# A depthwise convolution as matmuls: tap matrices of 128 by 128 exchanged for tap matrices of 64 by 64 in the four quarters of TensorE

**Profile.** One profiled execution on the slowest core, in us unless ns is written; L12 is line 12 of the kernel. 1 busy time (PEld: TensorE's weight loads), 2 busy tenths in 40 slices (PEclk: granted clock), 3 DMA queues, 4 the chain that ended last, 5 costly groups with the idle time before them and its releaser, 6 DMA issues.

```text
span 1563.5 us, 29282 instructions; the slowest of 8 cores (1555.6 to 1563.5 us)
## 1 busy us (share of the span) xinstructions
PE 1447.0 (93%) x9562; PEld 763.9 (49%) x9718; DVE 824.9 (53%) x1474; ACT 640.2 (41%) x1134; POOL 571.0 (37%) x574
## 2 busy tenths in 40 slices
PE   4699989989999989999899899799999999999997
PEld 2355445445644544444444565354555455444443
DVE  3557676565653544444455357764665245434345
ACT  4222457463745454242443123676646124302102
POOL 4566556352253211111126476565515431000002
PEclk9799999999999999999999999999999999999999
DMA  9765794667689999998868455624356274644513
GB/s 192 169 118 104 110 193 91 142 147 148 153 161 210 211 195 183 169 168 159 161 150 185 120 111 93 130 47 68 55 95 116 48 143 73 102 67 69 79 30 115
DMA packets 175097, 198.63 MB, mean 127 GB/s; under 512 B 12078, under 2 KB 156718, under 8 KB 174778
## 3 DMA queue, kind: packets, MB, share of 16 engines
q0 software_dynamic: 96704, 106.31, 46.4%
q1 hardware_dynamic: 78250, 90.45, 19.5%
HBM read 265.68 MB, written 39.31 MB: 195 GB/s over the span
## 4 chain that ended last, share of the span: by engine, by line
PE 80%; DMA 5%; issue 5%; ACT 5%; DVE 3%; POOL 2%; DVEq 0%; ACTq 0%; POOLq 0%; SPq 0%
PE ps L498 66%; PE ps L786 4%; DMA wbuf<-w_in 3%; PE ps L601 1%; DMA xin<-xp 1%; PE ps L613 1%; PE ps L1044 1%; PE ps L1019 1%; DMA xts<-xsm 1%; ACT zp L1381 1%; ACT v_bf L1389 1%; DVE td L1782 1%; PE ps L904 1%; POOL qT L2328 1%; PE ps L509 1%
## 5 line engine op out<-in xcount | busy, mean ns | idle before, releaser
L498 PE MATMUL ps<-actT,wbuf 128*128 128x512 bf16 x2236 | 510.6, 383 | 18.6 <-DMA wbuf<-w_in 4.9
L498 PEld LDWEIGHTS ps<-actT,wbuf 128*128 128x128 bf16 x2304 | 223.1, 99 | 280.1 <-issue 30.8
L498 PE MATMUL ps<-wbuf,actT 128*128 128x512 bf16 x1477 | 345.3, 382 | 9.0 <-ACT zTs L1547 1.6
L498 PE MATMUL ps<-wbuf,rT 128*128 128x512 bf16 x997 | 227.3, 383 | 1.9 <-issue 0.3
L498 PEld LDWEIGHTS ps<-wbuf,actT 128*128 128x128 bf16 x1536 | 146.4, 98 | 169.1 <-issue 13.5
L2155 DVE SCALAR_TENSOR_TENSOR rT<-ps,ta 128x512 bf16<-128x512 f32 x128 | 88.3, 691 | 145.1 <-ACT ta L1587 143.8
L1587 ACT ACTIVATE ta<-ps 128x512 f32<-128x512 f32 x128 | 76.3, 597 | 207.6 <-PE ps L498 207.6
L498 PEld LDWEIGHTS ps<-wbuf,rT 128*128 128x128 bf16 x1024 | 98.5, 98 | 117.9 <-issue 6.8
L2295 POOL TENSOR_TENSOR Ab<-wtab,chant 128x1152 bf16<-128x1152 bf16 x64 | 133.4, 2118 | 50.2 <-PE ps L786 42.8
L2175 DVE TENSOR_TENSOR merged<-ps,merged 128x512 f32<-128x512 f32 x128 | 88.0, 690 | 109.7 <-PE ps L498 108.7
L1782 DVE TENSOR_TENSOR td<-ps,cs 128x512 f32<-128x512 f32 x128 | 79.7, 684 | 33.3 <-PE ps L498 20.0
(11 more groups left out here) (255 smaller groups left out, 2027.2 us busy)
## 6 DMA issues: line engine op xcount, KB each, us to landing
wbuf<-w_in POOLq DMA_DIRECT2D x38, 1024.0 KB, 12.8
S32s<-sret SPq DMA_DIRECT2D x32, 512.0 KB, 8.7
srs<-S32s SPq DMA_DIRECT2D x32, 512.0 KB, 6.6
wbuf<-w_up POOLq DMA_DIRECT2D x16, 1024.0 KB, 14.2
wbuf<-w_dn POOLq DMA_DIRECT2D x16, 1024.0 KB, 10.9
Kb<-ck POOLq DMA_DIRECT2D x16, 512.0 KB, 11.4
Vb<-cv POOLq DMA_DIRECT2D x16, 512.0 KB, 11.4
yp<-merged SPq DMA_DIRECT2D x16, 512.0 KB, 2.9
```

The source lines that it names most:

```text
L498: ins = pe.matmul(out, lhsT(kc), rhs(kc), start=kc == 0, stop=kc == 7)
```

**Timings so far.**

| what | value |
|---|---|
| time, median of 3 runs | 1563.59 us (1563.26 to 1567.17) |
| the profiled execution's own time | 1565.0 us |
| its span, slowest core | 1563.5 us (the cores: 1555.6 to 1563.5) |
| TensorE matmul busy | 1447.0 us, 93% |
| weight loads | 763.9 us, 49% |
| VectorE busy | 824.9 us, 53% |
| ScalarE busy | 640.2 us, 41% |
| GpSimd busy | 571.0 us, 37% |
| share of the chain that ended last | TensorE 80%, DMA 5%, issue 5%, ScalarE 5%, VectorE 3% |

**Reference program.**

```python
def _conformer_conv(glu_in, conv_buf, conv_w, conv_b, ln_g, ln_b, w_conv_out):
    a, gt = jnp.split(glu_in, 2, axis=-1)
    u = a * jax.nn.sigmoid(gt)
    ext = jnp.concatenate([conv_buf.astype(u.dtype), u], axis=1)
    y = lax.conv_general_dilated(ext, conv_w[:, None, :].astype(u.dtype), (1,), 'VALID',
                                 dimension_numbers=('NWC', 'WIO', 'NWC'),
                                 feature_group_count=D_CONV) + conv_b
    y = _standardize(y) * ln_g.astype(jnp.float32) + ln_b.astype(jnp.float32)
    y = jax.nn.silu(y).astype(glu_in.dtype) @ w_conv_out
    return y, ext[:, -(CONV_WIDTH - 1):]
```

**Modification.** PH goes from 4 to 8 phases. A group is 16 channels by 8 phases on 128 partitions, and the 64 groups have 5 tap matrices each. Of each, only the blocks that join 8 channels to themselves are kept: a matmul takes rows 0 to 63 or 64 to 127 and writes partitions 0 to 63 or 64 to 127, with 128 columns. Two groups go in turn through the four quarters. The samples' matmuls are cut in the same way, with 32 output columns. GpSimd builds a turn's matrices in one instruction; the table of taps has 5120 bytes a partition in place of 2304 and is loaded again for tile 1. The tokens of each chunk of 128 are kept in order of phase (the input, the rotary tables, the retention mask and the output are permuted to fit). `up` is loaded by one DMA in runs of 128 tokens, `zp` is stored by four and `zc` loaded by two. Swish takes 64 instructions of 128 columns a tile in place of 32 of 256. What follows is the core of the diff; bookkeeping of tile places, constants and the samples' LayerNorm is left out.

```diff
 HD = 256
 NMEM = 256
 CW = 31
-PH = 4
-NG = 32
-MT = 9
+PH = 8
+CG = 16
+NG = 64
+MT = 5
+HL = MT - 1
+GS = 8
+QL = 4
+TW = GS * MT * PH
 NP = NT // PH
 PAST = 16384
...
-    scr_z = nc.dram_tensor("scr_z", [8, 128, PH, NP], BF16, kind="Internal").ap()
+    scr_z = nc.dram_tensor("scr_z", [8, 2, 2, 4, 2, 8, QL, NP], BF16, kind="Internal").ap()
...
         def s_conv_turn():
 
             pe.wait_ge(x9ld.s, x9ld.at("all"))
-            pe.wait_ge(x9z.s, x9z.at())
             for q in range(4):
                 key = ("s", "X9", q)
                 b, s, v = bank(key, a_out, *key)
                 if v:
                     pe.wait_ge(s, v)
-                for gi in range(8):
-                    g = 8 * q + gi
-                    for r in range(PH):
-                        ins = pe.transpose(PSB[b][32 * r:32 * r + 32, C(gi)], X9[:, r, 32 * g:32 * g + 32], ident_b)
+                for gi in range(16):
+                    ins = pe.transpose(PSB[b][:, 64 * gi:64 * gi + 64], X9[0:64, 16 * q + gi, :], ident_b[0:64, 0:64])
                 ins.then_inc(mm.s, mm.hit(*key))
             key = ("s", "X1")
             b, s, v = bank(key, a_out, *key)
             if v:
                 pe.wait_ge(s, v)
-            pe.wait_ge(x1ld.s, x1ld.at("all"))
+            pe.wait_ge(x1g.s, x1g.at("all"))
             for g in range(NG):
-                for r in range(PH):
-                    ins = pe.transpose(PSB[b][32 * r:32 * r + 32, g * SB:(g + 1) * SB], X1[0:SB, r, 32 * g:32 * g + 32],
-                                       ident_b[0:SB, 0:SB])
+                ins = pe.transpose(PSB[b][:, g * SB:(g + 1) * SB], X9[64:64 + SB, g, :], ident_b[64:64 + SB, 64:64 + SB])
             ins.then_inc(mm.s, mm.hit(*key))
 
         def s_conv(cc):
             if cc == 0:
-                s, v = fixed_bank(CT, ("s", "cv"), d_out, "s", "y")
-                if v:
-                    pe.wait_ge(s, v)
+                for k, b in enumerate(CTS):
+                    s, v = fixed_bank(b, ("s", "cv", k), d_out, "s", "y")
+                    if v:
+                        pe.wait_ge(s, v)
                 pe.wait_ge(a_out.s, a_out.at("s", "X1"))
-            for gi in range(4):
-                g = 4 * cc + gi
+            for bb in range(2):
+                cols = slice((2 * cc + bb) * SB, (2 * cc + bb + 1) * SB)
                 for m in range(MT):
-                    pe.matmul(PS[CT][:, g * SB:(g + 1) * SB], Ab[cc % 2][:, gi, m, :],
-                              ext[:, g, m * SB:(m + 1) * SB] if m < 8 else extn[:, g, :], start=m == 0, stop=m == MT - 1)
+                    for jj in range(4):
+                        for k in range(2):
+                            half, gi = slice(64 * k, 64 * k + 64), 4 * bb + jj
+                            g = GS * cc + gi
+                            pe.matmul(PS[CTS[k]][32 * jj:32 * jj + 32, cols], Ab[cc % 2][half, gi, m, 0:32],
+                                      ext[half, g, m * SB:(m + 1) * SB] if m < HL else extn[half, g, :],
+                                      start=m == 0, stop=m == MT - 1)
...
-                for gp in range(2):
-                    key = P + ("cv", cc, gp)
-                    b, s, v = bank(key, d_out, *P, "accQ", cc, gp)
+                bs = []
+                for k in range(2):
+                    b, s, v = bank(P + ("cv", cc, k), d_out, *P, "accQ", cc, k)
+                    bs.append(b)
                     if v:
                         pe.wait_ge(s, v)
-                    for gi in range(2):
-                        for m in range(MT):
-                            ins = pe.matmul(PS[b][:, gi * NP:(gi + 1) * NP], a[:, 2 * gp + gi, m, :],
-                                            us_[:, 2 * gp + gi, m:m + NP], start=m == 0, stop=m == MT - 1)
-                    ins.then_inc(mm.s, mm.hit(*key))
+                for gb in range(4):
+                    for m in range(MT):
+                        for k, j in ((0, 0), (1, 1), (0, 1), (1, 0)):
+                            rows, outs, g = slice(64 * k, 64 * k + 64), slice(64 * j, 64 * j + 64), 2 * gb + j
+                            ins = pe.matmul(PS[bs[k]][outs, gb * NP:(gb + 1) * NP], a[rows, g, m, :],
+                                            us_[rows, g, m:m + NP], start=m == 0, stop=m == MT - 1)
+                            if gb == 3 and m == MT - 1 and (k, j) == (0, 1):
+                                ins.then_inc(mm.s, mm.hit(*P, "cv", cc, 0))
+                ins.then_inc(mm.s, mm.hit(*P, "cv", cc, 1))
...
-                for g in (2 * i, 2 * i + 1):
+                for g in range(4 * i, 4 * i + 4):
                     ins = act.activation(zp[:, g, 0:NP], yv[:, g, :], AF.Silu, scale=cvp[:, 1, g:g + 1], bias=cvp[:, 2, g:g + 1])
...
-                    for gi in range(2):
-                        bias = cvp[:, 0, 4 * cc + 2 * gp + gi:4 * cc + 2 * gp + gi + 1]
-                        if (cc, gp) == (0, 0):
-                            ins = dve.tensor_scalar(accS[:, gi, :], ps[:, gi * NP:(gi + 1) * NP], bias, None, ALU.add)
-                        else:
-                            if gi == 0:
-                                dve.wait_ge(d_out.s, d_out.at(*P, "accS", *((cc, 0) if gp else (cc - 1, 1))))
-                            ins = dve.scalar_tensor_tensor(accS[:, gi, :], ps[:, gi * NP:(gi + 1) * NP], bias, accS[:, gi, :],
-                                                           ALU.add, ALU.add)
+                    if (cc, gp) == (0, 0):
+                        dve.wait_ge(d_norm.s, d_norm.at("bias sums"))
+                        ins = dve.tensor_tensor(accS, ps.rearrange("p (a b) -> p a b", a=4),
+                                                sml[:, 44:48].unsqueeze(2).broadcast_to([128, 4, NP]), ALU.add)
+                    else:
+                        dve.wait_ge(d_out.s, d_out.at(*P, "accS", *((cc, 0) if gp else (cc - 1, 1))))
+                        ins = dve.tensor_tensor(flat(accS), ps, flat(accS), ALU.add)
                     ins.then_inc(d_out.s, d_out.hit(*P, "accS", cc, gp))
...
+        def taps_load(u):
+            for i, sl in enumerate((slice(0, 2), slice(2, 8))):
+                pool.dma_start(out=wtab[:, sl, :], in_=taps[:, sl, :]).then_inc(tapld[i].s, tapld[i].hit(u))
 
         def tap_matrices(u, cc):
 
-            for gi in range(4):
-                g = 4 * cc + gi
-                ins = pool.tensor_tensor(Ab[cc % 2][:, gi].rearrange("p m (c k) -> p (m c) k", k=32),
-                                         wtab[:, g, :].unsqueeze(2).broadcast_to([128, MT * PH, 32]),
-                                         chant.unsqueeze(1).broadcast_to([128, MT * PH, 32]), ALU.mult)
-            ins.then_inc(p_tap.s, p_tap.hit("p", u, "A", cc))
+            pool.wait_ge(tapld[min(cc // 2, 1)].s, tapld[min(cc // 2, 1)].at(u))
+            pool.tensor_tensor(Ab[cc % 2].rearrange("p g m (h c l) -> p (g m h) c l", h=2, l=QL),
+                               wtab[:, cc, :].rearrange("p (a l) -> p a l", l=QL).unsqueeze(2).broadcast_to(
+                                   [128, 2 * GS * MT, 8, QL]),
+                               chant.unsqueeze(1).unsqueeze(3).broadcast_to([128, 2 * GS * MT, 8, QL]),
+                               ALU.mult).then_inc(p_tap.s, p_tap.hit("p", u, "A", cc))
 
...
                 pool.wait_ge(mm.s, mm.at("s", "pv", SB - 1))
+                taps_load(1)
                 tap_matrices(1, 0)
                 tap_matrices(1, 1)
 
...
-                for r in range(PH):
-                    sp.dma_start(out=up[s][32 * r:32 * r + 32, :, 8:8 + NP],
-                                 in_=scr_u[cc, :, r, :].rearrange("(g p) n -> p g n", g=4)).then_inc(
-                        upld[s].s, upld[s].hit(u, cc))
+                sp.dma_start(out=up[s][:, :, HL:HL + NP], in_=by_phase(scr_u[cc])).then_inc(upld[s].s, upld[s].hit(u, cc))
...
-                sp.dma_start(out=scr_z[kc], in_=zp[:, 4 * kc:4 * kc + 4, 0:NP]).then_inc(zst[kc % 2].s, zst[kc % 2].hit(u, kc))
+                for j in range(2):
+                    for h in range(2):
+                        sp.dma_start(out=scr_z[kc, h, :, :, j].rearrange("k b c q n -> (c q) (k b) n"),
+                                     in_=zp[64 * j + 32 * h:64 * j + 32 * h + 32, GS * kc:GS * kc + GS, 0:NP]).then_inc(
+                            zst[kc % 2].s, zst[kc % 2].hit(u, kc))
...
-                for g in range(4):
-                    sp.dma_start(out=(zc[kc] if kc < 7 else zc7[u])[32 * g:32 * g + 32, :, :],
-                                 in_=scr_z[kc, :, g, :].rearrange("(c p) n -> p c n", c=PH)).then_inc(
+                for h in range(2):
+                    sp.dma_start(out=(zc[kc] if kc < 7 else zc7[u])[:, QL * h:QL * h + QL, :],
+                                 in_=scr_z[kc, h].rearrange("k b j c q n -> (k b j c) q n")).then_inc(
...
-    taps = np.zeros((PH, 32, NG, MT, PH), f32)
+    taps = np.zeros((CG, PH, 8, GS, MT, PH), f32)
     for r in range(PH):
         for m in range(MT):
```

(95 more changed lines are left out.)

138 lines of the change are left out of this document (80 added, 58 removed).

**Outcome.** Change in run time: +1.6%.

The changed kernel took 1589.87 us as the median of four runs (1587.38 to 1653.33) against 1565.3 us before: a ratio of 1.0155, with a 95% interval of 1.0136 to 1.0174. It is 24 us slower. Runs with a whole die at a lower clock, as the one at 1653.33, count in the medians of this document and not in its ratios. Its profiled execution took 1587.38 us, with a span of 1585.8 us. In it the cores differ more than before: 1557.6 to 1585.8 us, where they stood at 1555.6 to 1563.5.

A forecast was written before the change was run, and what follows sets the result against it. TensorE was taken to set the pace in the two convolution stretches, one per 1024-token tile. The terms -32 + 5 - 2 + 4 = -25 us gave 1538.5 us; range 1526 to 1557.

The forecast's parts named there:

- The speed of a quarter matmul: Convolution stretches, TensorE: 27 ns per 64-column matmul, a chunk 2.1 us, 2.0 less than before; 32 us saved in 16 chunks.
- The samples' convolution: Samples' part: 36 to 80 matmuls a chunk, say 5 us more over eight chunks; half as many transposes, about 2 us less.
- Four us of new waits in all: Both convolution stretches: 4 us of new waits, at the turn of u and at the weights of tile 0.
- The counter-case: TensorE waits 2 us in each of 16 chunks, plus the samples' 5 us: 1569 us; chance of slower 0.06.
- Its other half, slower GpSimd: Counter-case alternative: short inner runs double GpSimd's time per element, so TensorE waits 2 us in each of 16 chunks.

**Why the prediction was wrong.**

The main cause: the convolution in quarters took 45 us off TensorE, and on the slowest core 42 us of new waits took their place, where the prediction had 4. TensorE ran into three feeds that were not ready: the load of `up` (18.6 us), the first tap matrices of tile 1 (12.2 us), and stops at which its own instructions seem to be late (16.2 us, against 5.0 before). The matmuls behind the waits then ran at a lower clock. That a shorter convolution alone is enough for this, without the quarters, one run shows: with the convolution cut to a third in the old form only 17 of 44 us were gained.

Of the 24 us by which the kernel was slower, 14 are of another kind. In all three runs of the ratio one or two pairs of neighbouring cores had a mean granted clock of 0.949 to 0.956, all others 0.963 or more, and the slowest of the others took 14 us less. Without them the ratio would be about 1.0063 in place of 1.0155, an estimate. Whether the changed kernel causes these pairs is not shown: it has three such runs, and was not run again beside its variants. The gains of the reliefs are to be read from both ratios:

| relief applied to the changed kernel | ratio to the kernel before | gain from 1.0155 | gain from the estimated 1.0063 |
|---|---|---|---|
| weights issued behind the load of `up` | 0.9989 | 26 us | 12 us |
| no second load of the taps | 1.0037 | 18 us | 4 us |
| a fifth of the samples' matmuls | 0.9971 | 29 us | 14 us |
| all three | 0.9889 | 42 us | 27 us |

- **The speed of a quarter matmul** was forecast at 27 ns, 2.1 us a turn, as an estimate from a full weight load with 16 columns. It measured 1.32 us, 16.5 ns for a weight load and its matmul. So 16 x (4.11 - 1.32) = 45 us were removed at full clock, not 32. The direction was right and the size too small. The Trainium skill, "TensorEngine Tiling (Array Packing)", section Tiling Modes, says that different tiles can do their weight loads and matmuls in parallel; the trace agrees, since 128 columns one after another would take 57 ns, half of the 114 ns (4.10 us / 36) that 256 columns took before, and a pair now takes 16.5.
- **The samples' convolution** was forecast to cost 5 us more by its matmuls, and their turn to save 2. Neither came: 80 pairs take 0.87 us where 36 took 0.91, and the transposes take 2.04 + 1.75 us where they took 1.97 + 0.42 + 0.86. What the samples' part cost was something the sum didn't have: TensorE's idle time under issue in the stretch of tile 1 rose from 5.0 us before (3.9 + 1.1) to 16.2, at fixed places of the program. With a fifth of these matmuls it was 4.1 us, and the stretch of tile 1 took 89.1 us in place of 103.3, as the mean of the cores; 6 of these 14 us are the matmuls' own. The Trainium skill, "Runtime: NRT & Kernel Launch", section Instruction fetch mechanics, has instructions refilled in blocks of 256 with a cost that is mostly hidden. The places of the stops agree with such blocks: between the first two lie 29 GLU pairs of weight load and matmul, 80 samples' pairs and 14 of the convolution, 246 instructions and the waits, and between the next ones 498, 496, 252 and 248. If they are these refills, which no row of the trace names, the cost was not hidden here: 7.77 us at one stop.
- **"Four us of new waits in all"** is the step that failed most. What came was 42 us on the slowest core. The prediction read 2.11 us for the issue of the load of `up` and gave it a chunk of lead. Issue is not landing: with weight blocks issued ahead, it took 14.29 and 18.41 us, and TensorE waited 18.6 us for it. Part of the lead had been the old turn's own 4 us of convolution; that is argued from the order of the issues. Once the turn was shorter, GpSimd issued weights at 127.02 and `up` followed at 129.28, where before it had gone first, at 135.61 against 136.02. With the weights held back until `up` had landed, it landed within 3.75 us. But TensorE then waited 5.4 to 8.1 us for a weight block: from the start of tile 0's convolution to the samples' transposes the kernel took 780.5 us in place of 782.9, as the mean of the cores. So the late load is shown as the cause of this wait, and its cure alone wins little in tile 0.
- **The second load of the tap table** was in the diff and had no term in the sum. It came with a wait of TensorE for tap matrices, 12.2 us. Without it that wait was gone, but a wait for `up` of 7.4 to 14.4 us stood in its place, and the stretch of tile 1 was 1.4 us shorter on average. The table was late behind the same weight blocks as `up`, and closing one of two late feeds leaves the other.
- **The granted clock** had no term either. From 110 to 160 and from 910 to 960 us it was 0.97 and 1.00 before, and 0.85 and 0.79 after. A turn that followed a wait took 2.35 us at 0.50, in place of 1.32 at 1.00. From 67 to 152 and from 855 to 950 us it was 0.97 and 0.96 before and 0.86 and 0.80 after. The short convolution in the old form, with full-size matmuls, had 0.89 and 0.84 there, so the low clock goes with the gaps and does not need the quarters. Apart from the 14 us of the pairs, how much of the loss is clock was not separated: the experiments change waits and clock together.
- **The counter-case** named the right danger, that the turn of u takes longer than a chunk, at 1569 us. It priced it as 2 us in each of 16 chunks; what came were a few waits of 5 to 14 us. Its 1569 us also leave out the 2 us that the transposes were to save. Its other half, slower GpSimd, did not come: the matrices took 4.53 us, as forecast from the elements.

What stays open: whether the changed kernel brings the pairs at a lower clock about, how the rest of the loss splits between waits and clock, and whether the bytes to be moved in the stretches would hold TensorE up even with the best order of the loads. That the three gains seem not to add (0.0266 of 0.0468) comes from counting the pairs three times: from the estimated 1.0063 it is 0.0174 of 0.0192.

**What to carry to other kernels.**

Before a gain on the busiest engine is booked, ask for each thing it consumes when that thing was issued, what was issued just ahead of it in the DMA queues, and how long it took to land at its worst. Here the median was 3.8 us and the worst 18.41. An engine that is busy 94% hides late feeds behind its own work; a faster one also moves forward the transfers that it releases, and these can pass the one that it needs next. Of a new load in the diff, even a small one, write down who waits for it. And before gains of single edits are compared or added, look at the clock of each core in the runs that they are measured from: here 14 us that sat in two to four cores of the changed kernel's runs stood in every gain.

**What the hardware showed that was not expected.**

- A pair of weight load and matmul in quarters of 64 by 64 takes 16.5 ns (80 in 1.32 us), and in 64 by 32 with 16 columns about 11 ns (80 in 0.87 us). Transposes of 64 rows that write all 128 partitions take 32 ns (64 in 2.04 us), so that half as many of them took no less time than 128 into strips of 32 (15.4 ns each).
- With such short instructions TensorE stops at fixed places of its program, for up to 7.8 us at a time, with no semaphore to wait for.
- One load of 256 KB took 3.75 us ahead of 2 weight blocks and 18.41 us behind them.
- After a wait of 13.50 us the granted clock was 0.50, and 80 pairs took 2.35 us in place of 1.32.
- In three runs of one kernel pairs of neighbouring cores had a mean clock of 0.949 to 0.956 and took up to 14 to 15 us more than the others; in one of them the two cores had 0.81 from 950 to 1100 us, where the other six had 0.93 to 0.95.
